# A three-layer transformer kernel on one core: norm boundaries on VectorE alone, gated products one panel later

## The edit

At a boundary VectorE now multiplies all eight tiles by the root and adds `f`, in groups of one, one, two, two and two tiles; POOL takes no part. ScalarE writes the squares of tile t into `f`'s tile t, which is no longer needed, instead of two alternating buffers, and TensorE sums them three tiles behind the projection. The split of the panel two ahead moves in front of the wait for the sum of squares. `x` is restored by VectorE, one tile in each of eight gate-up panels (two in each of four mixer panels), with the reciprocal in two halves. In the gate-up stages behind a boundary the product of panel t is formed in panel t+1 and the remainder `a_lo` in panel t+2, the rounding on ScalarE likewise later, and the programs of ScalarE and VectorE are written out panel by panel instead of looped; TensorE's stays a loop. Cut to its core:

```diff
-    first = z_squares(b)
-
-    def square_sum(t):
-        pe.wait_ge(k.sq_ready, first + t + 1)
-        k.nc.tensor.matmul(k.mb[:, 2, 0:n], k.mean_ones[:, :], k.sq[:, (first + t) % 2, W], start=t == 0,
-                           stop=t == KT).then_inc(k.sq_used, 1)
+    done = 0
+
+    def square_sum():
+        nonlocal done
+        pe.wait_ge(k.sq_ready, z_squares(b) + done + 1)
+        moving = k.sq[:, 0, W] if done == 0 else k.f[:, done - 1, W]
+        r = k.nc.tensor.matmul(k.mb[:, 2, 0:n], k.mean_ones[:, :], moving, start=done == 0, stop=done == KT)
+        done += 1
+        return r
     p = Panel.of(start, loop)
     panel_begin(k, pe, p)
     for t in range(KT):
@@ -694,10 +695,11 @@
                            t == 0, t == KT - 1)
         if t == KT - 1:
             last.then_inc(k.panel_done, 1)
-        if t > 0:
-            square_sum(t - 1)
-    square_sum(KT - 1)
-    square_sum(KT)
+        if t >= SUMS_BEHIND:
+            square_sum()
+    while done < KT:
+        square_sum()
+    square_sum().then_inc(k.z_sums, 1)
...
+SUMS_BEHIND = 3
+Z_GROUPS = ((0, 1), (1, 2), (2, 4), (4, 6), (6, 8))
+
+
+def act_z(k, act, b, post, W, gain, start, size, loop=0):
 
     a = k.nc.scalar.activation
-    first = z_squares(b)
-
-    def square(t):
-        act.wait_ge(k.sq_used, first + t + 1)
-        a(k.sq[:, (first + t) % 2, W], k.x[:, t, W], ACT.Square).then_inc(k.sq_ready, 1)
     act.wait_ge(k.stat_done, b + 1)
     act_root(k, post)
     for t in range(KT):
         act.wait_ge(k.z_ready, (b - 1) * KT + (t + 1))
         a(k.h_hi[:, t, W], k.x[:, t, W], ACT.Copy, scale=gain(t)).then_inc(k.hh_ready, 1)
-        if t > 0:
-            square(t - 1)
-    square(KT - 1)
-    act.wait_ge(k.sq_used, first + KT + 1)
-    a(k.sq[:, (first + KT) % 2, W], k.root[:, W], ACT.Square, scale=float(np.sqrt(8 * EPS))).then_inc(k.sq_ready, 1)
-    act.wait_ge(k.sq_used, first + KT + 3)
+        if t == 0:
+            a(k.sq[:, 0, W], k.root[:, W], ACT.Square, scale=float(np.sqrt(8 * EPS))).then_inc(k.sq_ready, 1)
+        else:
+            a(k.f[:, t - 1, W], k.x[:, t - 1, W], ACT.Square).then_inc(k.sq_ready, 1)
+    a(k.f[:, KT - 1, W], k.x[:, KT - 1, W], ACT.Square).then_inc(k.sq_ready, 1)
+    split_hi(k, act, Panel.of(start, loop).ahead2(), size)
+    act.wait_ge(k.z_sums, b)
     a(k.scale[:, W], k.mb[:, 2, 0:W.stop - W.start], ACT.Sqrt).then_inc(k.scale_root, 1)
 
 
-def dve_z(k, dve, b, W, gain):
+def dve_z(k, dve, b, W, gain, start, size, loop=0):
 
     v = k.nc.vector
-    dve.wait_ge(k.root_ready, b + 3)
-    if b == 1:
-        dve.wait_ge(k.meta_zero, 1)
-    else:
-        dve.wait_ge(k.x_done, b - 1)
-    own = [t for t in range(KT) if t not in POOL_TILES]
-    for t in own:
-        v.tensor_tensor(k.x[:, t, W], k.x[:, t, W], k.root[:, W], ALU.mult)
-    dve.drain()
-
-    def z(t):
-        if t in POOL_TILES:
-            dve.wait_ge(k.u_ready, (b - 1) * len(POOL_TILES) + POOL_TILES.index(t) + 1)
-        v.tensor_tensor(k.x[:, t, W], k.x[:, t, W], k.f[:, t, W], ALU.add).then_inc(k.z_ready, 1)
+
+    def u(g):
+        s = slice(*g)
+        v.tensor_tensor(k.x[:, s, W], k.x[:, s, W], over(k.root[:, W], g[1] - g[0]), ALU.mult)
+
+    def z(g):
+        s = slice(*g)
+        v.tensor_tensor(k.x[:, s, W], k.x[:, s, W], k.f[:, s, W], ALU.add).then_inc(k.z_ready, g[1] - g[0])
 
     def rest(t):
         dve.wait_ge(k.hh_ready, (b + 1) * KT + (t + 1))
         v.scalar_tensor_tensor(k.h_lo[:, t, W], k.x[:, t, W], gain(t), k.h_hi[:, t, W].bitcast(F32), ALU.mult,
                                ALU.subtract).then_inc(k.hl_ready, 1)
-    for t in range(KT):
-        z(t)
-        if t > 1:
-            rest(t - 2)
-    rest(KT - 2)
-    rest(KT - 1)
+    dve.wait_ge(k.root_ready, b + 3)
+    if b == 1:
+        dve.wait_ge(k.meta_zero, 1)
+    u(Z_GROUPS[0])
+    dve.drain()
+    z(Z_GROUPS[0])
+    u(Z_GROUPS[1])
+    dve.drain()
+    z(Z_GROUPS[1])
+    u(Z_GROUPS[2])
+    rest(0)
+    dve.drain()
+    z(Z_GROUPS[2])
+    rest(1)
+    u(Z_GROUPS[3])
+    rest(2)
+    dve.drain()
+    z(Z_GROUPS[3])
+    rest(3)
+    u(Z_GROUPS[4])
+    rest(4)
+    dve.drain()
+    z(Z_GROUPS[4])
+    for t in (5, 6, 7):
+        rest(t)
+    split_lo(k, dve, Panel.of(start, loop).ahead2(), size)
...
-def dve_undo(k, dve, b, W):
-
-    k.nc.vector.reciprocal(k.rstd[:, W], k.root[:, W]).then_inc(k.r_ready, 1)
-
-
-def pool_z(k, pool, b, W):
-
-    g = k.nc.gpsimd
-    pool.wait_ge(k.root_ready, b + 3)
-    for t in POOL_TILES:
-        g.tensor_tensor(k.x[:, t, W], k.x[:, t, W], k.root[:, W], ALU.mult).then_inc(k.u_ready, 1)
-    pool.wait_ge(k.r_ready, b)
-    g.tensor_tensor(k.x[:, :, W], k.x[:, :, W], over(k.rstd[:, W], KT), ALU.mult)
-    pool.drain().then_inc(k.x_done, 1)
+def dve_undo_root(k, W, half):
+
+    n = (W.stop - W.start) // 2
+    c = slice(W.start + half * n, W.start + (half + 1) * n)
+    k.nc.vector.reciprocal(k.rstd[:, c], k.root[:, c])
+
+
+def dve_undo(k, W, t):
+
+    k.nc.vector.tensor_tensor(k.x[:, t, W], k.x[:, t, W], k.rstd[:, W], ALU.mult)
 
 
 def act_gate_up_z(k, act, i, start, W, nxt, loop=0):
 
     z = i - 1
-
-    def one(t, p, ahead_size):
-        ahead(split_hi, k, act, p, ahead_size, GU_K)
+    a = k.nc.scalar.activation
+
+    def rounded(t):
+        act.wait_ge(k.a_ready, z * FT + (t + 1))
+        a(k.a_hi[:, t, W], k.a_ff[:, t % 2, W], ACT.Copy).then_inc(k.ah_ready, 1)
+
+    def sigmoid(t):
         act.wait_ge(k.t1_ready, z * FT + (t + 1))
-        k.nc.scalar.activation(k.sig[:, p.par, W], k.t_ff[:, p.par, W], ACT.Sigmoid).then_inc(k.sig_ready, 1)
-        act.wait_ge(k.a_ready, z * FT + (t + 1))
-        k.nc.scalar.activation(k.a_hi[:, bass.ds(t, 1), W].rearrange("p a n -> p (a n)"), k.a_ff[:, p.par, W],
-                               ACT.Copy).then_inc(k.ah_ready, 1)
-    section(act, start, GU, one, loop, nxt)
+        a(k.sig[:, t % 2, W], k.t_ff[:, t % 2, W], ACT.Sigmoid).then_inc(k.sig_ready, 1)
+    for t in range(GU):
+        p = Panel.of(start + t, loop)
+        if t == GU - 1:
+            sigmoid(t)
+            rounded(t - 1)
+            rounded(t)
+            split_hi(k, act, p.ahead2(), nxt)
+            continue
+        if t > 0:
+            split_hi(k, act, p.ahead2(), GU_K if t < GU - 2 else nxt)
+        sigmoid(t)
+        if t > 0:
+            rounded(t - 1)
 
 
 def dve_gate_up_z(k, dve, b, i, start, W, nxt, loop=0):
@@ -1151,33 +1173,47 @@
     n = W.stop - W.start
     v = k.nc.vector
     c = k.scale[:, W]
-
-    def rest(t, par):
+    z = i - 1
+
+    def scaled(t, p):
+        dve.wait_ge(k.panel_done, p.count(3))
+        v.tensor_tensor(k.t_ff[:, t % 2, W], k.acc[:, 2 * p.par, 0:n], c, ALU.mult).then_inc(k.t1_ready, 1)
+        v.tensor_tensor(k.g_ff[:, t % 2, W], k.acc[:, 2 * p.par + 1, 0:n], c, ALU.mult).then_inc(k.acc_free, 1)
+
+    def product(t):
+        dve.wait_ge(k.sig_ready, i * FT + (t + 1))
+        v.tensor_tensor(k.t_ff[:, t % 2, W], k.sig[:, t % 2, W], k.t_ff[:, t % 2, W], ALU.mult)
+        dve.drain()
+        v.tensor_tensor(k.a_ff[:, t % 2, W], k.t_ff[:, t % 2, W], k.g_ff[:, t % 2, W],
+                        ALU.mult).then_inc(k.a_ready, 1)
+
+    def rest(t):
         dve.wait_ge(k.ah_ready, i * FT + (t + 1))
-        a = bass.ds(t, 1)
-        v.tensor_tensor(k.a_lo[:, a, W].rearrange("p a n -> p (a n)"), k.a_ff[:, par, W],
-                        k.a_hi[:, a, W].rearrange("p a n -> p (a n)").bitcast(F32),
+        v.tensor_tensor(k.a_lo[:, t, W], k.a_ff[:, t % 2, W], k.a_hi[:, t, W].bitcast(F32),
                         ALU.subtract).then_inc(k.al_ready, 1)
-
-    def one(t, p, ahead_size, behind=True):
-        dve.wait_ge(k.panel_done, p.count(3))
-        v.tensor_tensor(k.t_ff[:, p.par, W], k.acc[:, 2 * p.par, 0:n], c, ALU.mult).then_inc(k.t1_ready, 1)
-        v.tensor_tensor(k.g_ff[:, p.par, W], k.acc[:, 2 * p.par + 1, 0:n], c, ALU.mult).then_inc(k.acc_free, 1)
-        if behind:
-            rest(t - 1, 1 - p.par)
-        ahead(split_lo, k, dve, p, ahead_size, GU_K)
+    for t in range(GU):
+        p = Panel.of(start + t, loop)
+        scaled(t, p)
+        if t > 0:
+            product(t - 1)
+        if t == GU - 1:
+            dve.drain()
+            rest(t - 2)
+            dve.drain()
+            product(t)
+            rest(t - 1)
+            split_lo(k, dve, p.ahead2(), nxt)
+            rest(t)
+            continue
+        if t > 0:
+            split_lo(k, dve, p.ahead2(), GU_K if t < GU - 2 else nxt)
+        if t > 1:
+            rest(t - 2)
+        if t in (2, 3):
+            dve_undo_root(k, W, t - 2)
+        if 4 <= t < 4 + KT:
+            dve_undo(k, W, t - 4)
         dve.drain()
-        dve.wait_ge(k.sig_ready, i * FT + (t + 1))
-        v.tensor_tensor(k.t_ff[:, p.par, W], k.sig[:, p.par, W], k.t_ff[:, p.par, W], ALU.mult)
-        dve.drain()
-        v.tensor_tensor(k.a_ff[:, p.par, W], k.t_ff[:, p.par, W], k.g_ff[:, p.par, W],
```

(57 more changed lines are left out.)

## What the kernel has to compute

```python
def rmsnorm(x, gain):
    xf = x.astype(jnp.float32)
    y = xf * lax.rsqrt(jnp.mean(xf * xf, axis=-1, keepdims=True) + RMS_EPS)
    return (y * gain.astype(jnp.float32)).astype(x.dtype)

def swiglu(h, w_gu, w_down):
    gate, up = jnp.split(h @ w_gu, 2, axis=-1)
    return (jax.nn.silu(gate) * up) @ w_down
...
        h = h + 0.5 * rmsnorm(swiglu(rmsnorm(h, g_pre_ffn1[l]), w_ffn1_gu[l], w_ffn1_down[l]), g_post_ffn1[l])
        mix = token_mixer(rmsnorm(h, g_pre_mix[l]), key_valid, ...)
        h = h + rmsnorm(mix, g_post_mix[l])
        h = h + 0.5 * rmsnorm(swiglu(rmsnorm(h, g_pre_ffn2[l]), w_ffn2_gu[l], w_ffn2_down[l]), g_post_ffn2[l])
```

## The kernel as it stood

| | |
|---|---|
| median of three runs | 2324.83 us |
| the profiled execution, its own time | 2320.95 us |
| its span | 2318.7 us |
| TensorE matmul busy | 2033.2 us (88%) |
| VectorE busy | 1445.8 us (62%) |
| ScalarE busy | 1016.6 us (44%) |
| POOL busy | 168.7 us (7%) |
| mean granted TensorE clock | 0.919 of full speed |
| chain that ended last | TensorE 54%, VectorE 23%, ScalarE 11%, issue 5% |

### One profiled run, no edit

One profiled execution on the slowest core, in us unless ns is written; L12 is line 12 of the kernel. 1 busy time (PEld: TensorE's weight loads), 2 busy tenths in 40 slices (PEclk: granted clock), 3 DMA queues, 4 the chain that ended last, 5 costly groups with the idle time before them and its releaser, 6 DMA issues.

```text
span 2318.7 us, 38325 instructions
## 1 busy us (share of the span) xinstructions
PE 2033.2 (88%) x14932; PEld 1944.3 (84%) x14932; DVE 1445.8 (62%) x2193; ACT 1016.6 (44%) x1421; POOL 168.7 (7%) x182
## 2 busy tenths in 40 slices
PE   8899548887889989998898889998999898889897
PEld 7899428885879989998888889998999787878887
DVE  5977545544666557655655766656665666576664
ACT  2333244332355445543443455535563353345542
POOL 0510011000000000000300010001000310000000
PEclk7899678777989999999998999999999999999998
DMA  7575000000435534452322434443454322353452
GB/s 314 200 264 209 0 24 1 0 0 18 146 126 182 203 124 147 163 181 101 128 85 84 143 123 148 169 176 109 165 175 161 121 79 92 103 188 109 162 181 93
DMA packets 43384, 301.22 MB, mean 130 GB/s; under 512 B 4688, under 2 KB 6880, under 8 KB 11024
## 3 DMA queue, kind: packets, MB, share of 16 engines
q1 hardware_dynamic: 42688, 296.90, 36.6%
q0 software_dynamic: 592, 2.87, 0.4%
HBM read 298.70 MB, written 1.05 MB: 129 GB/s over the span
## 4 chain that ended last, share of the span: by engine, by line
PE 54%; DVE 23%; ACT 11%; issue 5%; DVEq 4%; DMA 1%; ACTq 1%; POOL 0%; POOLq 0%; SPq 0%
PE acc L665 12%; PE acc L667 12%; PE acc L666 12%; DVE w_lo L636 11%; ACT w_hi L629 9%; DVE t_ff L1171 2%; DVE a_ff L1173 2%; PE acc L2294 1%; PE mb L686 1%; PE mb L775 1%; PE mb L1735 1%; PE acc L1735 1%; DVE a_lo L1158 1%; DVEq L1297 1%; DVE x L1098 1%
## 5 line engine op out<-in xcount | busy, mean ns | idle before, releaser
L665 PE MATMUL acc<-h_hi,w_hi 128*128 128x272 f32 (+1 forms) x2960 | 882.3, 298 | 127.7 <-DVE w_lo L636 81.6
L666 PE MATMUL acc<-h_lo,w_hi 128*128 128x272 f32 (+1 forms) x2960 | 860.7, 291 | 0.0
L667 PE MATMUL acc<-h_hi,w_lo 128*128 128x272 f32 (+1 forms) x2960 | 859.0, 290 | 0.0
L636 DVE TENSOR_TENSOR w_lo<-land,w_hi 128x2048 fp32r<-128x2048 f32 (+2 forms) x251 | 587.4, 2341 | 269.8 <-ACT w_hi L629 269.3
L665 PEld LDWEIGHTS acc<-h_hi,w_hi 128*128 128x128 f32 x2960 | 575.2, 194 | 147.3 <-issue 87.3
L629 ACT ACTIVATE w_hi<-land 128x2048 fp32r<-128x2048 f32 (+2 forms) x251 | 481.1, 1917 | 242.7 <-PE acc L667 173.4
L666 PEld LDWEIGHTS acc<-h_lo,w_hi 128*128 128x128 f32 x2960 | 576.4, 195 | 1.8
L667 PEld LDWEIGHTS acc<-h_hi,w_lo 128*128 128x128 f32 x2960 | 576.2, 195 | 0.0
L665 PE MATMUL acc<-a_hi,w_hi 128*128 128x272 f32 (+1 forms) x880 | 252.3, 287 | 7.8 <-DVE w_lo L636 4.1
L667 PE MATMUL acc<-a_hi,w_lo 128*128 128x272 f32 (+1 forms) x880 | 252.1, 286 | 0.0
L666 PE MATMUL acc<-a_lo,w_hi 128*128 128x272 f32 (+1 forms) x880 | 250.9, 285 | 0.0
(11 more groups left out here) (513 smaller groups left out, 2799.7 us busy)
## 6 DMA issues: line engine op xcount, KB each, us to landing
land<-in_w_gu SPq DMA_DIRECT2D x110, 1024.0 KB, 4.8
land<-in_w_in SPq DMA_DIRECT2D x65, 1024.0 KB, 4.9
land<-in_w_down SPq DMA_DIRECT2D x40, 1408.0 KB, 6.0
ada_first<-in_w_ada SPq DMA_DIRECT2D x24, 1024.0 KB, 8.3
land<-in_w_ab SPq DMA_DIRECT2D x24, 512.0 KB, 3.5
land<-in_w_out SPq DMA_DIRECT2D x12, 1024.0 KB, 4.9
land<-in_w_in_single SPq DMA_DIRECT2D x6, 512.0 KB, 3.5
const<-in_const POOLq DMA_DIRECT2D x1, 1134.0 KB, 5.4
```

What stands on the lines that cost most here:

```text
L636: k.nc.vector.tensor_tensor(k.w_lo[:, p.par, 0:size * P], k.land[:, p.par, 0:size * P], k.w_hi[:, p.par, 0:size * P].bitcast(F32), ALU.sub ...
L665: mm(out, k.w_hi[:, par, c], hi, start=start, stop=False)
L666: mm(out, k.w_hi[:, par, c], lo, start=False, stop=False)
L667: return mm(out, k.w_lo[:, par, c], hi, start=False, stop=stop)
```

## Forecast, written ahead of the run

Where the change acts, TensorE was taken to wait for VectorE, and VectorE for ScalarE or POOL. Gains of 10 (first `h_lo`) + 20 (restoring) + 16 + 13 (gate-up gaps) = 59 us gave 2266 us, range 2246 to 2290 us.

## On the chip

The edit saved 3.0% of the run time.

The changed kernel takes 2253.16 us (median of four runs, 2249.69 to 2258.32) against a median of 2324.3 us before, 71 us less. The ratio of the mean times is 0.9701, 95% interval 0.9676 to 0.9725; ratios further down are of means too. Run again later it took 2260.12 us against 2325.66 us, 0.9717 (0.9698 to 0.9735). The profiled execution took 2258.32 us, its span 2256.5 us.

A forecast was written before the change was run, and what follows sets the result against it.

The forecast's parts named there:

- the waits that were to go: TensorE's waits at six boundaries (10 us), behind POOL's restoring of `x` (20 us) and in gate-up panel pairs (16 and 13 us).
- the term of the table loads: Looped gate-up stages: written out with later activation rounding, TensorE runs without gaps, 16 us in three stages, 13 in the last.
- the boundaries into the mixer: Counted among six boundaries, each to gain about 1.6 us at the first `h_lo` and 3.3 us from POOL's restoring.
- the rounding of the activations a panel later: Gate-up stages: with the program written out, rounding plus remainder fit inside a panel; shares the 16 and 13 us.
- the earlier first `h_lo`: Each of six boundaries: first `h_lo` some 3.5 us after the root instead of 5, about 1.6 us each, 10 us.
- the restoring of `x` that no longer stops VectorE: After each boundary: `a_lo` took 4.69 us in place of 0.43; about 3.3 us gained each, 20 us.
- six boundaries alike: All six boundaries were credited equally: 1.6 us each for the first `h_lo`, 3.3 us each for the restoring; 10 + 20 us.
- The way to the other side: Boundaries and first ten panels: VectorE finishes last, `h_lo` and `w_lo` 1 to 2 us later, 2335 us; slower: chance 0.04.

## Looking back

### Why the prediction was right or wrong

The forecast was 2266 us, a range of 2246 to 2290 us, and 59 us of gain; 71 us were measured, 66 us in a second round. The direction held, and so did the waits that were to go. That the sum came near is partly luck: the term of the table loads was some 9 us too small, and the boundaries into the mixer were credited with 6 to 9 us that the traces do not show.

**The main cause: table loads in the gate-up loop.** The prediction said that ScalarE's loop of two panels held a table load of 1.28 us ahead of a weight rounding, and that writing it out would let TensorE run without gaps, for 16 + 13 = 29 us. One round of the kernel before, from the timelines of ScalarE, VectorE and TensorE:

```profile
...
1456.88 0.43 ACT L1144 ACTIVATE a_hi<-a_ff 128x272 f32 x1 [3.28 <-DVE a_ff L1173]
1457.33 1.28 ACT L629 ACT_TABLE_LOAD   x1
1458.62 1.92 ACT L629 ACTIVATE w_hi<-land 128x2048 fp32r<-128x2048 f32 x1
...
1460.58 2.29 DVE L636 TENSOR_TENSOR w_lo<-land,w_hi 128x2048 fp32r<-128x2048 f32 x1 [2.66 <-ACT w_hi L629]
...
1463.00 0.39 PE L665 MATMUL acc<-h_hi,w_hi 128*128 128x272 f32 x1 [0.78 <-DVE w_lo L636]
...
```

The load stands between two roundings, `w_lo` follows the second one, and TensorE waits for `w_lo`. With only ScalarE's program written out in the kernel before, so that the loads fell away, the kernel took 2286.35 us, 38 us less, and the four FFN stages 39.3 us less: over half of the whole gain. The cause was right, the term mis-sized. The prediction took TensorE's idle time from its busy time, 0.77 us of a pair of panels; but a matmul is recorded as 0.29 us while one starts every 0.125 us, so the busy time reaches into each gap. The pair took 13.06 us and takes 12.03 us in the changed kernel, as without the loads (two panels of 6.01 us): 1.03 us, and 1.72 us (13.14 to 11.42 us) at 256 columns. Eight pairs of 1.03 us in three stages and eight of 1.72 us in the last give 38 us. The reason that the prediction gave for the load, a loop body that ends on another function than it begins with, does not fit the rows: a pair begins and ends with a rounding, and the sigmoid stands between. In both kernels whose gate-up loops hold loads, the loop is entered after a square root; that this is the reason was not run by itself.

The Trainium skill, page "ScalarE: Activation LUTs", section "What ACT_TABLE_LOAD costs", gives 1283 ns for the load and a drain of some 1380 ns beside it; the trace agrees on the load, 1.28 us, and shows it 0.02 us behind the operation before it and the next one 0.01 us behind its end, so no such drain stood there.

**What the prediction put together that was not needed together.** It credited the written-out program and the rounding of the activations a panel later jointly with the closed gap. Either alone closes it. With the loads put back into the changed kernel, in its later order, the pair stayed at 12.03 us and the four FFN stages took 841.6 us against 843.2 us. There the load runs before the panel ends, and ScalarE still waits 1.31 us for TensorE behind it; in the old order it stood between the end of a panel and the next rounding. Once the loads were out, the later order added little: with it, the early split and the new order of the squares, but POOL's work in these stages as before, the FFN stages took 862.7 us against 867.0 us.

**POOL's work at the boundaries.** The prediction gave 4.9 us to each of six boundaries: 1.6 us for the earlier first `h_lo`, 3.3 us for the restoring of `x` that no longer stops VectorE, with the earlier split. The first wait fell from 5.74 to 3.58 us, 2.2 us. In the four FFN stages both of POOL's parts put back cost 19.5 us in a trace, where the forecast for the same four was 19.6 us with the early split; by the medians the whole kernel lost 14 us. The parts did not simply add up in the traces: 5.1 us for the products alone and 7.1 us for the restoring alone. TensorE's idle time did, 7.8 and 6.5 us against 15.1 us together; what the lower clock took, by an estimate from the traces, did not, so nearly all of the excess of 7.3 us is the clock. In the changed order the restoring costs a wait of 1.7 us, not the 3.7 us of before. VectorE's idle time in a panel, 1.4 us (9.16 of 12.03 us busy in a pair), would explain most of the difference; that is argued, not shown by a run.

**The step that failed: six boundaries alike.** The two that lead into the mixer were to give 9.8 us; the two mixer stages gave 0.4 us in the profiled executions, 3.8 us with the changed kernel's second trace. POOL's restoring had stretched a `w_lo` to 6.25 us in the first mixer stage too, but TensorE waited only 1.42 us for it before the change:

```profile
...
1115.14 0.39 PE L665 MATMUL acc<-h_hi,w_hi 128*128 128x272 f32 x1 [1.42 <-DVE w_lo L636]
...
```

In the first 60 us of the two stages TensorE's waits fell by 2.7 and 2.9 us, not by 4.9 us: the first `h_lo` gave 2.2 us and `w_lo` 1.2 and 1.4 us, but the wait for `p`, a result of VectorE, grew from 2.20 to 2.90 us, as two operations of the restoring now stand in front of the one that forms it (5.68 us from the `w_lo` before it in place of 4.97 us). So the changed kernel was 2.4 and 3.0 us ahead at that wait, 56 us into the stage. In the second mixer stage TensorE then waits 1.5 and 0.3 us for `fp`, another result of VectorE, where it did not before, and 1.1 us is left at the end. In the first one what is left hangs on the granted clock. Windows from 60 to 70 us into it, of the kernel before, the changed one, and the changed one again (length, TensorE's busy time and matmuls, the other engines; third from the end the mean granted clock):

```profile
...
1137.17:1147.17 10.00, 7.76 (x56) 6.99 (x55) 7.06 (x29) 3.10 (x11) 0.00 (x0) 1.00 0.29 105
...
```
```profile
...
1124.53:1134.53 10.00, 8.59 (x40) 7.58 (x40) 5.39 (x27) 2.09 (x10) 0.00 (x0) 0.67 0.23 94
...
```
```profile
...
1127.91:1137.91 10.00, 8.59 (x59) 7.52 (x58) 5.76 (x28) 2.71 (x14) 0.00 (x0) 0.96 0.23 94
...
```

The same program started 40 matmuls at a mean clock of 0.67 in one execution, with over five microseconds at 0.50, the level of 1.2 GHz, and 59 at 0.96 in another. Over all eight traces this stage took 277.2 to 280.6 us at a mean clock of 0.94 or 0.95 and 284.2 to 286.6 us at 0.92. A gain of 2.4 us there cannot be told from that with single traces; at the same mean clock of 0.95 the stage took 279.86 us before and 277.15 us in the changed kernel's second trace, 2.7 us less.

**The way to the other side** that the prediction named, VectorE as the last to finish, did not come: with all products and the restoring VectorE is busy 9.16 us of 12.03 us in a pair of panels, and TensorE does not wait in them. What the change cost is a longer wait for `a_lo` at the start of the second projection, 0.8 to 1.2 us before and 1.9 to 2.2 us after in each FFN stage, and the 0.7 us more for `p` in each mixer stage.

What stays open: why the granted clock falls a second time in an FFN stage in some of these kernels and not in others, behind waits of the same length (1.9 us for `a_lo` with both parts on POOL, where it fell, and 1.8 to 1.9 us with the products alone, where it did not); where the restoring alone lost what its median shows beyond the FFN stages; and where the medians' gain goes beyond the 62.2 us of the traces.

### What to carry to other kernels

Before spending engine time on a reorder, look for table loads inside a loop body: a load ahead of the operation that the next stage waits for cost time in every round here (1.0 to 1.7 us), and either writing the loop out or giving the load a place where its engine idled removed that cost. Read a stage's gain from the distance of equal instructions in successive rounds, not from the bottleneck engine's busy time, which reaches into the gaps. A POOL operation in one piece, 4.90 us, held a VectorE operation for 4.13 us, of which TensorE felt 1.7 us. Small VectorE pieces in its place cost TensorE no wait in the gate-up panels, but 0.7 us in the mixer, where two of them stood ahead of a result that TensorE waited for. And read the clock beside the waits: two changes whose waits add up need not add up in time.

### What the runs showed of the hardware

POOL's operation of 4.90 us stopped a VectorE operation with two operands in SBUF for its rest (4.13 us in place of 0.43 us), while two others with one operand in PSUM ran beside it at 0.44 and 0.43 us. The Trainium skill, page "SBUF — State Buffer", section "SBUF: two separate sides", describes the pair of ports that VectorE and GpSimd share as an exclusive lock for the whole instruction, which a VectorE operation with two SBUF inputs also needs against a GpSimd operation that reads SBUF, as this one does; the trace agrees on both counts. Beside POOL's six products, pieces of some 0.96 us, single VectorE operations took 1.00 us in place of 0.43 to 0.49 us.

The mean granted clock in the mixer differed between two executions of one program, 0.67 and 0.96 over the same 10 us of the stage, although TensorE had been busy 7.10 us of the 10 us before in both, at a granted clock of 0.88 and 0.87.
